# Bias rows replicated by SyncE pair by pair, and bias tiles loaded head by head between weight chunks

## What was changed

SyncE issues the replications of a pass directly, six at a time, behind a semaphore of their own for the stored bias. The first pass's tiles go in two halves of 24: those of `hh` = 0 behind eight chunks, those of `hh` = 1 behind twelve. VectorE waits for the half that it reads, at units 0 and 4, instead of for both halves at unit 0. The second and third pass's tiles keep their place behind 20 and 32 chunks, and their first halves wait for four units fewer. The replications of the second pass go behind the first pass's tiles, ahead of chunk 12, those of the third behind the second's, ahead of chunk 20.

```diff
-            def load_bands(jp):
+            def spread_a(jp):
+                for hh in range(2):
+                    for g in range(NG):
+                        head = HPG * g + 2 * jp + hh
+                        src = bass.AP(a_bias_dram.tensor, head * A_BIAS, [[0, 32], [1, A_BIAS]])
+                        sp.dma_start(a_bias_rows[head], src).then_inc(a_rows[jp], 16)
+
+            def load_bands(jp, hh):
                 sp.wait_ge(a_rows[jp], 16 * 2 * NG)
                 if jp:
-                    sp.wait_ge(m_ready, UNITS * jp)
-                for hh in range(2):
-                    for b in range(QB):
+                    sp.wait_ge(m_ready, UNITS * jp - QB * (1 - hh))
+                for b in range(QB):
...
-                            sp.dma_start(dst, src).then_inc(band_landed, 16)
+                        sp.dma_start(dst, src).then_inc(band_landed[hh], 16)
...
-            done = 1
-            for jp in range(NJ):
-                with sp.Fori(done, BANDS_AFTER[jp]) as i:
-                    four(i)
-                done = BANDS_AFTER[jp]
-                load_bands(jp)
-            with sp.Fori(done, N_CHUNKS // RING) as i:
+            four(1)
+            sp.wait_ge(a_bias_stored, 16)
+            spread_a(0)
+            load_bands(0, 0)
+            four(2)
+            load_bands(0, 1)
+            spread_a(1)
+            four(3)
+            four(4)
+            load_bands(1, 0)
+            load_bands(1, 1)
+            spread_a(2)
+            for i in range(5, 8):
+                four(i)
+            load_bands(2, 0)
+            load_bands(2, 1)
+            with sp.Fori(8, N_CHUNKS // RING) as i:
                 four(i)
...
                 if t == 1:
-                    act.dma_start(a_bias_dram, bias_sb[0:HA, 0:A_BIAS]).then_inc(bias_stored, 16)
+                    act.dma_start(a_bias_dram, bias_sb[0:HA, 0:A_BIAS]).then_inc(a_bias_stored, 16)
...
-            act.wait_ge(bias_stored, 16)
-            for jp in range(NJ):
-                spread_a(jp)
             act.wait_ge(bias_done, 2)
...
             def a_maxima(i):
                 hh, b = i // QB % 2, i % QB
-                if i % UNITS == 0:
-                    dve.wait_ge(band_landed, 16 * 2 * QB * (QB + 2) * (i // UNITS + 1))
+                if i % QB == 0:
+                    dve.wait_ge(band_landed[hh], 16 * QB * (QB + 2) * (i // UNITS + 1))
```

More of the change, by code:

```diff
@@ L48 @@
 GRP0 = HPG
-BANDS_AFTER = (3, 5, 8)
 DOWN_BANKS = (4, 5, 2, 3)
@@ L317, in build @@
     bias_copied = sem("bias_copied")
+    a_bias_stored = sem("dilated_bias_stored")
     bias_stored = sem("bias_stored")
@@ L358, in build @@
     gate_ready = sem("gate_ready")
-    band_landed = sem("band_landed")
+    band_landed = [sem(f"band_landed{i}") for i in range(2)]
     band_c_landed = sem("band_c_landed")
@@ new lines, in load_bands @@
+                for b in range(QB):
+                    r = slice(32 * b, 32 * b + 32)
+                    for b2 in range(QB):
+                        at = (2 * jp + hh) * 32 * A_BIAS + (4 * (b2 - b) + 12) * SPAN + 31
+                        src = bass.AP(a_bias_rows.tensor, at, [[A_BIAS - 1, 32], [SPAN, 7], [1, 32]])
+                        dst = band_a[r, hh, 0:7 * P].rearrange("p (d c) -> p d c", d=7)[:, :, 32 * b2:32 * b2 + 32]
+                        sp.dma_start(dst, src).then_inc(band_landed[hh], 16)
+                    for g in (1, 2):
+                        at = (HPG * g + 2 * jp + hh) * 32 * A_BIAS + (15 - 4 * b) * SPAN + 31
+                        src = bass.AP(a_bias_rows.tensor, at, [[A_BIAS - 1, 32], [4 * SPAN, QB], [1, 32]])
+                        w = slice((6 + g) * P, (7 + g) * P)
+                        dst = band_a[r, hh, w].rearrange("p (d c) -> p d c", d=QB)
+                        sp.dma_start(dst, src).then_inc(band_landed[hh], 16)
@@ L1172, in ada_parts @@
                     nc.scalar.activation(u_hi[:, t, :], tmp[:, t % 2, :], ACT.Copy).then_inc(u_hi_ready, 1)
[L1173 to L1179, removed]
             begin("a_in")
@@ L1260, in _ @@
                     if jp == 0 and g == 2:
-                        act.wait_ge(bias_stored, 32)
+                        act.wait_ge(bias_stored, 16)
                         for head in range(HC):
```

## What the kernel has to compute

```python
def mixer_dilated(u, w_in, w_out, rel_bias):
    q, k, v, gate = jnp.split(u @ w_in, 4, axis=-1)
    ...
    for g, (window, dil) in enumerate(DIL_GROUPS):   # ((128, 1), (512, 4), (2048, 16))
        hs = slice(g * HEADS_PER_GROUP_A, (g + 1) * HEADS_PER_GROUP_A)
        o, l = dilated_window_attention(q[:, :, hs], k[:, :, hs], v[:, :, hs], rel_bias[:, hs], window, dil)
        ...
    # inside: s = q.k * Dh**-0.5 + bias(relative position), masked; softmax
    wts = jax.nn.softmax(jnp.stack(lses, axis=0), axis=0)
    o = jnp.concatenate([outs[g] * wts[g][..., None] for g in range(3)], axis=2)
    y = o.reshape(B, S, WIDTH_A) * jax.nn.silu(gate)
    return y @ w_out
```

## The kernel as it stood

| What | Value |
|---|---|
| Median time, 3 runs | 3089.13 us |
| Profiled execution: time, span | 3089.77 us, 3088.0 us |
| TensorE busy over the span | 2861.1 us (93%) |
| ScalarE, VectorE, GpSimd busy | 924.0, 1512.2, 1121.7 us |
| 70 to 80 us: TensorE busy, DMA share | 0.00 us of 10, 0.99 |
| 100 to 110, 110 to 120, 120 to 130 us: DMA share | 0.95, 1.04, 1.01 |
| 130 to 140 us: TensorE busy, DMA share | 2.25 us of 10, 0.43 |
| 140 to 150 us: TensorE busy, granted clock | 7.07 us of 10, 0.53 |
| `dilated_bias_rows` (replication) DMAs | 18 of 244.1 KB, median 6.5 us from issue to landing |
| `band_a` tile DMAs of the first pass | 48 of 28.0 KB, issued from 102.87 to 137.5 us |

### Profiler output for the unedited kernel

One profiled execution on the slowest core, in us unless ns is written; L12 is line 12 of the kernel. 1 busy time (PEld: TensorE's weight loads), 2 busy tenths in 40 slices (PEclk: granted clock), 3 DMA queues, 4 the chain that ended last, 5 costly groups with the idle time before them and its releaser, 6 DMA issues.

```text
span 3088.0 us, 35641 instructions
## 1 busy us (share of the span) xinstructions
PE 2861.1 (93%) x13280; PEld 2335.5 (76%) x13280; DVE 1512.2 (49%) x1987; ACT 924.0 (30%) x1269; POOL 1121.7 (36%) x461
## 2 busy tenths in 40 slices
PE   6699989999898999988999979988999989899997
PEld 5588857787586788876888858876888868678885
DVE  3443457787664544135543046755443056554412
ACT  2233323553312322234222233333222231232222
POOL 1322333112243444431544422323444434344443
PEclk9799999999899999989999989999999989999998
DMA  7743222101132223330333322212333323222332
GB/s 274 228 134 92 84 68 89 42 27 56 55 96 75 89 95 96 101 121 28 110 98 99 102 74 67 75 41 68 97 99 97 102 68 96 82 82 95 98 100 89
DMA packets 106120, 284.92 MB, mean 92 GB/s; under 512 B 38669, under 2 KB 38797, under 8 KB 104675
## 3 DMA queue, kind: packets, MB, share of 16 engines
q1 hardware_dynamic: 98496, 253.14, 26.4%
q10 hardware_dynamic: 7507, 30.14, 2.9%
HBM read 280.98 MB, written 8.85 MB: 94 GB/s over the span
## 4 chain that ended last, share of the span: by engine, by line
issue 64%; POOL 23%; PE 11%; POOLq 1%; DVE 1%; DMA 0%; ACT 0%; ACTq 0%; DVEq 0%
POOL w_lo L526 23%; PE ps L404 4%; PE ps L405 4%; PE ps L406 4%; DMA hot<-in_onehot 0%; POOLq L525 0%; POOLq L164 0%; PE ps L540 0%; DVE x L1981 0%; DVE tmp L1975 0%; DVE rs L443 0%; PE ps L435 0%; ACT w_hi L397 0%; DVE acc L2026 0%; DVE y L2024 0%
## 5 line engine op out<-in xcount | busy, mean ns | idle before, releaser
L526 POOL TENSOR_TENSOR w_lo<-w_raw,w_hi 128x1024 fp32r<-128x1024 f32 x452 | 1120.8, 2483 | 1951.8 <-ACT w_hi L397 1951.6
L404 PE MATMUL ps<-u_hi,w_hi 128*128 128x512 f32 x2240 | 909.7, 406 | 102.1 <-DVE u_lo L1813 58.2
L405 PE MATMUL ps<-u_lo,w_hi 128*128 128x512 f32 x2240 | 883.7, 394 | 0.0
L406 PE MATMUL ps<-u_hi,w_lo 128*128 128x512 f32 x2240 | 882.8, 394 | 0.0
L397 ACT ACTIVATE w_hi<-w_raw 128x1024 fp32r<-128x1024 f32 x452 | 474.7, 1054 | 879.1 <-PE ps L406 786.0
L404 PEld LDWEIGHTS ps<-u_hi,w_hi 128*128 128x128 f32 x2240 | 427.3, 191 | 213.9 <-DVE u_lo L1813 65.3
L405 PEld LDWEIGHTS ps<-u_lo,w_hi 128*128 128x128 f32 x2240 | 428.0, 191 | 98.2 <-issue 12.0
L406 PEld LDWEIGHTS ps<-u_hi,w_lo 128*128 128x128 f32 x2240 | 427.2, 191 | 90.4
L406 PE MATMUL ps<-h_hi,w_lo 128*128 128x512 f32 x704 | 278.4, 395 | 0.0
L405 PE MATMUL ps<-h_lo,w_hi 128*128 128x512 f32 x704 | 278.3, 395 | 0.0
L404 PE MATMUL ps<-h_hi,w_hi 128*128 128x512 f32 x704 | 278.3, 395 | 0.0
(11 more groups left out here) (266 smaller groups left out, 3317.9 us busy)
## 6 DMA issues: line engine op xcount, KB each, us to landing
w_raw<-in_stream SPq DMA_DIRECT2D x452, 512.0 KB, 3.6
late_ring<-in_ada_late ACTq DMA_DIRECT2D x32, 512.0 KB, 5.0
ada_ring<-in_ada SPq DMA_DIRECT2D x8, 1024.0 KB, 7.9
dilated_bias_rows<-dilated_bias ACTq DMA_DIRECT2D x18, 244.1 KB, 6.5
band_a<-dilated_bias_rows SPq DMA_DIRECT2D x96, 28.0 KB, 2.0
x<-in_x SPq DMA_DIRECT2D x8, 256.0 KB, 5.6
bias_rows<-bias_scratch ACTq DMA_DIRECT2D x4, 512.0 KB, 8.5
out_yT<-x SPq DMA_DIRECT2D x8, 256.0 KB, 2.0
```

What stands on the lines that cost most here:

```text
L404: nc.tensor.matmul(o, w[0], v[0], start=start, stop=False)
L405: nc.tensor.matmul(o, w[0], v[1], start=False, stop=False)
L406: return nc.tensor.matmul(o, w[1], v[0], start=False, stop=stop)
L526: nc.gpsimd.tensor_tensor(w_lo[:, s, :], w_raw[:, s, :], w_hi[:, s, :].bitcast(F32), ALU.subtract).then_inc(lo_ready, 1)
```

## A guess before measuring

Once the first layer is under way, TensorE was taken to bound the kernel. The terms 4 (first gap) + 10 (second gap) + 2 (clock) - 1 (DMA traffic) = 15 us saved gave 3074 us, range 3066 to 3083 us.

## On the chip

Change in run time: -0.4%.

The changed kernel took 3078.98 us (median of 6 runs, 3074.16 to 3079.59), beside 3090.15 us for the kernel before in the same runs. The ratio is 0.996, with a 95% interval of 0.9948 to 0.9972: faster by about 11 us. The profiled execution took 3078.85 us, its span is 3077.0 us against 3088.0 us, 11.0 us less. One of the ten executions of the kernel with the replications alone moved (Experiment 2) took 5866.67 us; its median and ratio are those of the other nine.

The account below looks back on a forecast made before the run.

Parts of the forecast that it names:

- the first gap: TensorE's 19.44 us idle up to 88.27 us: head bias copy starts some 4 us earlier, leaving about 15 us.
- the second gap: TensorE's 10.68 us idle up to 142.93 us, behind ScalarE's wait for weight chunk 12: 10 us taken away.
- The whole saving: After the first layer starts, TensorE stays busy, so idle time removed earlier comes off the end one for one.
- More DMA traffic at the wrong time: Six 244 KB replications where DMA engines are already full, and six in the opening: charged 1 us.
- the landing of chunk 12: SyncE's weight chunk, behind 24 tiles and six replications, lands near 125 us, about when ScalarE asks for it.
- the clock: Matmuls behind the second gap ran at half the clock (0.53 granted in 140 to 150 us): 2 us more gained.
- The counter-case: Replications and tiles delay weight and late-row loads; opening loses 5 us, chunk 12 as late as before: 3093 us.

Follow-up runs that it names:

- Experiment 2: The kernel before with the replications alone moved: SyncE issues all 18 behind chunk 7, tiles stay; 3085.99 us, ratio 0.9992.

## Afterwards

### Why the prediction was right, and where two of its terms were not

The forecast was 3074 us, between 3066 and 3083 us, with faster at 0.86; 3078.98 us is faster and in the range, but the gain was 11 us and not 15. The profiled executions can be laid out in the stretches that the two gaps of TensorE mark, in us:

| Kernel | End of the first gap | Work to the second gap | Second gap | From there to the first transposition | Rest of the span |
|---|---|---|---|---|---|
| Before | 88.27 | 43.98 | 10.68 | 10.05 | 2935.0 |
| The change | 83.58 | 45.04 | 3.31 | 10.05 | 2935.0 |
| The change, the second pass's replications behind chunks 12 to 15 | 82.94 | 44.54 | 0 | 7.08 | 2934.9 |
| Replications on SyncE alone | 83.53 | 45.45 | 7.83 | 11.06 | 2936.1 |
| Tiles alone | 86.88 | 45.84 | 0 | 7.07 | 2935.5 |

The main cause of the measured outcome is that weight chunk 12 no longer stands behind all 48 bias tiles of the first pass in SyncE's queue, together with VectorE's waiting for half of them at a time. ScalarE runs in order: while it waited 13.96 us for that chunk it could not copy the values out that TensorE needed. With the tiles in halves around chunks 8 to 11 the chunk is issued at 118.62 instead of 137.85 us. The tiles moved alone, with VectorE's waits, made the kernel 10.75 us faster, without touching the first gap (19.48 us). The two parts of that edit were not tried apart. Before, VectorE waited 12.81 us for tiles, until 138.90 us, and ScalarE for the chunk until 141.45 us; the chunk's wait ended last and released TensorE, but only 2.55 us after VectorE's, so an earlier chunk without the halved wait may have been worth far less; no run shows it.

- The whole saving was expected to pass to the end, because TensorE is busy without a break behind the gaps. It does: all 11.0 us are gained by 142 us, and the rest of the span is 2935.0 us before and after. (With the tiles alone moved the rest took 0.5 us longer, with the replications alone 1.1 us; no run shows why.)
- The first gap was to lose some 4 us, not the 10.23 us that the DMA issues on ScalarE take, since the copy behind them needs TensorE's result of 68.5 us. Right: it lost 4.3 us (19.44 to 15.10), and 15.11 us with the replications moved alone. The Trainium skill says in "DMA: Bandwidth & Descriptors", section "Issuing engines are not separate DMA queues", that initiating DMAs on several engines at once saves only the time that a sequencer takes to initiate them. The trace agrees: no more than the issue time came back, 4.3 us of 10.23.
- More DMA traffic at the wrong time was charged 1 us. The work between the gaps took 1.06 us longer (45.04 against 43.98), the size that was charged. Of it 0.74 us is a third gap of TensorE between the two, which grew from 3.57 to 4.31 us; whether the added DMA traffic did that was not tested.
- The step that failed is the landing of chunk 12 "near 125 us, about when ScalarE asks for it". ScalarE did ask at 124.0 us, but the chunk was there at 130.45 us, so the second gap lost 7.4 us and not 10. The issue was not the miss: 17 us of tiles less, 4 us of replications more and a start 4 us earlier put it at 120.85 us (137.85 - 17 + 4 - 4), and it came at 118.62 us. That left about 4 us for the landing, and it took 11.8 us, against 3.6 us before. The chunk now falls into a stretch in which both queues load the DMA engines (share 1.01 in 110 to 120 us and 1.02 in 120 to 130 us). The six replications of the second pass were in the sum, at 4 us (4.75 us measured), but they were what kept the gap open. With those six behind chunks 12 to 15 the chunk was issued at 114.39 us and came at 125.87 us, the gap closed, and the kernel took 3072.97 us. Its landing still took 11.5 us, so what the six cost is the time for which they hold up its issue; an effect of their bytes can't be seen.
- The other term that was mis-sized is the clock, 2 us. It brought nothing, since only the kernels in which the gap closed got it back. From the end of the gap to the first transposition the work takes 7.07 or 7.08 us where the gap is gone, and 10.05 us after a gap of 3.31 and of 10.68 us alike: 2.98 us more in both. (After the gap of 7.83 us, with the replications alone moved, it takes 11.06 us, so the price is not one fixed amount.) The granted clock, full before the gap, is 0.50 (1.2 GHz) behind it in all three and 1.00 (2.4 GHz) where TensorE did not stop. The Trainium skill describes this in "TensorE: Matmul & The Clock Gate", Part 1: "the default state is throttled, and activity releases the throttle". The trace agrees: the clock was at 0.50 after TensorE had stood still, and back at 1.00 once it had worked on.
- The counter-case, in which the loads are held up in both places, the opening loses 5 us and chunk 12 lands as late as before, did not come: the first gap ended 4.69 us earlier, and the chunk was there 11.0 us earlier (130.45 against 141.45 us).

So 15 became 11: 4.34 + 0.35 us for the first gap and what lies before it, less 1.06 between the gaps, plus 7.37 for the second, plus nothing for the clock, is 11.00 us.

The two parts of the change do not add. Tiles alone gave 10.75 us, replications alone 2.5 us (the interval includes no change; 4.0 us in the profiled span), both together 11.2 us. What the first gap gains, 4.3 us, the replications in front of chunk 12 take back at the second: 3.31 us of gap and 2.97 us of clock.

What stays open: how much of the slow landing of chunk 12 is due to the bias rows that ScalarE replicates for the later attention layer, the late modulation rows or the tiles was not tried. Nor is it shown why the half clock lasted 6.3 us behind two of the gaps and 8.5 us behind the third.

### What to carry to other kernels

In a queue that one engine works off in order, look at what stands ahead of the transfer that another in-order engine will ask for next: transfers that are needed only later cost their issue time there. And price a transfer in the stretch into which the change moves it, not by its median. Where the remainder of a gap may still drop TensorE's clock, count the clock only if the gap closes: here the last 3.31 us of gap were worth 6.3.

### What the runs showed of the hardware

- A 512 KB chunk was there 3.6 us after its issue at 137.85 us, when the DMA share stood at 0.44, and 3.7 us after its issue at 131.59 us with the replications alone moved. It was there 10.6 to 11.8 us after its issue at 114 to 119 us in three kernels, at a share of 1.01 to 1.04 in 110 to 120 us and of 0.93 to 1.02 in 120 to 130 us. In the changed kernel, 95 to 135 us, the queues (packets, MB, share of the 16 engines) were these:

```profile
q10 hardware_dynamic: 1952, 7.08, 49.3%
q1 hardware_dynamic: 6006, 4.74, 41.0%
```

  ScalarE's queue (q10) and SyncE's (q1) together take 90% of the engines' time, though SyncE's moved only 4.74 MB in its 6006 packets.
- The issue itself can become slow. In the kernel before SyncE needed 1.90 us for four tiles of 28.0 KB at 105 us (0.44 to 0.45 us each) and 4.38 us for four of the same size at 121 us (0.46 to 1.91 us each). The DMA share does not tell the two apart: it was 0.95 in 100 to 110 us and 1.01 in 120 to 130 us. The late refills on ScalarE look alike but are another thing. Each takes 0.33 to 0.37 us to issue at 109 us and at 118 us; the 7.97 us hold a wait between the two, for VectorE, which itself waited for a late row until 124.68 us:

```profile
105.68 1.90 SPq L479 DMA_DIRECT2D band_a<-dilated_bias_rows  x4
...
109.14 1.65 ACTq L1230 DMA_DIRECT2D late_ring<-in_ada_late  x2
...
118.36 7.97 ACTq L1230 DMA_DIRECT2D late_ring<-in_ada_late  x2
121.03 4.38 SPq L479 DMA_DIRECT2D band_a<-dilated_bias_rows  x4
```

- The spell at half the clock behind a gap did not follow the gap's length: 6.3 us behind 3.31 and behind 10.68 us, and 8.5 us behind 7.83 us, where it cost 3.98 us (11.06 - 7.08).
